# Other issue times for the sample-value, output-gate and S5-output loads of a hybrid decoder layer

**Trace summary.** How to read it: one execution, slowest core, us unless ns; L and a number is a source line. 1 busy time by engine, 2 the same in 40 slices (tenths; PEclk the granted TensorE clock), 3 DMA queues, 4 the chain that set the end, 5 groups by cost and what they waited for, 6 DMA issues and landing times.

```text
span 1205.8 us, 24116 instructions
## 1 busy us (share of the span) xinstructions
PE 1170.4 (97%) x9734; PEld 1126.8 (93%) x9734; DVE 815.8 (68%) x1493; ACT 509.3 (42%) x854; POOL 175.2 (15%) x145
## 2 busy tenths in 40 slices
PE   8999999999898999999999999999999999999996
PEld 8988889998788999998999999999999999999995
DVE  6995777557787557798627863686458743886556
ACT  5411212436756446665314541354125522554335
POOL 5210000100000244200210021001200120001453
PEclk9999999999899999999999999999999999999998
DMA  8431223528344410411372227222731265122512
GB/s 297 117 121 50 89 86 112 178 70 212 113 120 172 177 36 38 140 37 46 84 261 90 55 64 272 107 56 54 247 124 55 57 205 179 39 73 55 194 41 101
DMA packets 84815, 139.31 MB, mean 116 GB/s; under 512 B 26360, under 2 KB 52504, under 8 KB 84696
## 3 DMA queue, kind: packets, MB, share of 16 engines
q1 hardware_dynamic: 84704, 137.77, 35.5%
HBM read 97.89 MB, written 40.03 MB: 114 GB/s over the span
## 4 chain that ended last, share of the span: by engine, by line
PE 81%; DVE 12%; ACT 2%; issue 2%; DMA 2%; POOL 0%; SPq 0%; DVEq 0%; POOLq 0%; ACTq 0%
PE psum L1940 31%; PE psum L1912 15%; PE psum L1615 12%; PE psum L1634 6%; PE psum L2023 4%; PE psum L1692 4%; PE psum L1604 1%; DMA st<-in_xT 1%; DVE QK L2345 1%; PE psum L1819 1%; DVE R L2539 1%; PE psum L1745 1%; PE psum L1774 1%; DVE R L2745 1%; PE psum L1820 1%
## 5 line engine op out<-in xcount | busy, mean ns | idle before, releaser
L1940 PE MATMUL psum<-XH,wh 128*128 128x258 f32 x640 | 181.4, 284 | 2.2 <-ACT ub L1313 1.8
L1940 PE MATMUL psum<-XH,wl 128*128 128x258 f32 x640 | 181.1, 283 | 0.0
L1940 PE MATMUL psum<-TR,wh 128*128 128x258 f32 x640 | 181.0, 283 | 0.0
L1940 PE MATMUL psum<-XL,wh 128*128 128x258 f32 x640 | 180.0, 282 | 0.7 <-issue 0.7
L1563 POOL TENSOR_TENSOR wl<-raw,wh 128x512 fp32r<-128x512 f32 (+2 forms) x36 | 57.7, 1608 | 569.3 <-ACT wh L1262 558.6
L1940 PEld LDWEIGHTS psum<-XH,wh 128*128 128x128 f32 x640 | 121.0, 189 | 2.9 <-issue 2.9
L1912 PE MATMUL psum<-AH,wl 128*128 128x344 f32 x384 | 123.1, 321 | 0.0
L1912 PE MATMUL psum<-AL,wh 128*128 128x344 f32 x384 | 123.1, 321 | 0.0
L1912 PE MATMUL psum<-AH,wh 128*128 128x344 f32 x384 | 122.9, 320 | 0.0
L1940 PEld LDWEIGHTS psum<-XL,wh 128*128 128x128 f32 x640 | 121.5, 190 | 0.9 <-issue 0.9
L1940 PEld LDWEIGHTS psum<-XH,wl 128*128 128x128 f32 x640 | 120.9, 189 | 0.0
(11 more groups left out here) (402 smaller groups left out, 2803.0 us busy)
## 6 DMA issues: line engine op xcount, KB each, us to landing
raw<-in_w_up SPq DMA_DIRECT2D x44, 512.0 KB, 4.0
ub<-rscr SPq DMA_DIRECT2D x16, 516.0 KB, 4.5
rscr<-ub SPq DMA_DIRECT2D x16, 516.0 KB, 3.6
raw<-in_w_dn SPq DMA_DIRECT2D x32, 256.0 KB, 3.1
raw<-in_w_units SPq DMA_DIRECT2D x15, 512.0 KB, 5.0
fscr<-st SPq DMA_DIRECT2D x10, 516.0 KB, 3.0
R<-in_xT SPq DMA_DIRECT2D x8, 516.0 KB, 7.9
RS<-rscr SPq DMA_DIRECT2D x8, 516.0 KB, 4.6
```

Of the source, the lines that this page charges most:

```text
L1940: ins = nc.tensor.matmul(psum[:, bank, 0:QW], a[:, k * P:(k + 1) * P], x, start=(start and p_ == 0), stop=(stop and p_ == 2), skip_group_c ...
```

**Old kernel.**

- median of 3 runs: 1206.0 us
- profiled execution: 1207.56 us, span 1205.8 us
- TensorE matmul busy: 1170.4 us (97%)
- TensorE weight load busy: 1126.8 us (93%)
- VectorE busy: 815.8 us (68%)
- ScalarE busy: 509.3 us (42%)
- GpSimd busy: 175.2 us (15%)
- mean granted TensorE clock: 0.993
- chain that ended last: TensorE 81%, VectorE 12%, ScalarE 2%, issue 2%, DMA 2%

**Computes.**

```python
proj = x @ w_in[l]
q, fz, iv, g, u = jnp.split(proj, [D_HGRN, 2 * D_HGRN, 3 * D_HGRN, 4 * D_HGRN], axis=-1)
o_a, sa = hgrn2_mixer(q, fz, iv, g, lower_bounds[l], hgrn_norm_g[l], s_hgrn[l])
# HGRN2: S_t = diag(f_t) S_{t-1} + k_t v_t^T,  o_t = S_t^T q_t
#        o = rmsnorm(o) * norm_g * sigmoid(g)
o_b, sr, si = s5_mixer(u, ...)   # y = Re(C h) + D u;  y = gelu(y);  y * sigmoid(y @ w_glu)
mix = jnp.concatenate([o_a, o_b], axis=-1) @ w_out[l]
x = layer_norm(ALPHA * x + mix, ln1_g[l], ln1_b[l])
ff, nb = conv_ffn(x, w_up[l], conv_w[l], conv_b[l], w_down[l], buf[l])
x = layer_norm(ALPHA * x + ff, ln2_g[l], ln2_b[l])
```

**Change tried.** The load of VB for heads 1 to 3 leaves the `s0_load` step and becomes a step of its own (`vl`); the load of SG for the later heads leaves `hp_load` and becomes `gld`; the S5 output loads are split into two for the step `y` and two for the step `y2`. The strings of `SLOTS` say where the new steps stand.

```diff
--- before.py
+++ after.py
@@ -102,9 +102,9 @@
 ]
 SLOTS = [
     ("1 1", "2", "2", "2 load+ 1", "2 s0", "sig+ 2 vb", "2 a+ 1", "2 b+"),
-    ("2 kt", "1 kv 1", "1 o save 1", "1 ms0 1 load+ ms1", "1 s0 ms2 1", "1 vb sig+ f0 1", "1 f1 a+ 1 y", "f2 2 b+"),
-    ("1 kt x gelu0", "1 kv 1 gelu1", "1 o save gl0", "ms0 1 ms1 gelu2 load+ gl1 gelu3", "1 s0 gl2 ms2 q3 gl3", "1 sig+ f0 f1 f2 glu 2", "2 a+ vb 1", "1 b+"),
-    ("1 kt 1", "1 kv 1 mld0", "2 o save", "1 ms0 1 ms1 f0", "1 s0 1 ms2 mld1 f1 f2", "2 z out 2 zh 1 zl mld2 wload", "1 mix0 1 mix1", "1 ml0 vb ml1 mix2 1 ml2"),
+    ("2 kt", "1 kv 1 vl gld", "1 o save 1", "1 ms0 1 load+ ms1", "1 s0 ms2 1", "1 vb sig+ f0 1", "1 f1 a+ 1 y", "f2 2 b+"),
+    ("vl y2 1 kt x gelu0", "1 kv 1 gelu1 gld", "1 o save gl0", "ms0 1 ms1 gelu2 load+ gl1 gelu3", "1 s0 gl2 ms2 q3 gl3", "1 sig+ f0 f1 f2 glu 2", "2 a+ vb 1", "1 b+"),
+    ("1 kt 1 vl", "1 kv 1 mld0", "2 o save", "1 ms0 1 ms1 f0", "1 s0 1 ms2 mld1 f1 f2", "2 z out 2 zh 1 zl mld2 wload", "1 mix0 1 mix1", "1 ml0 vb ml1 mix2 1 ml2"),
 ]
 TAIL = "kt 1 kv 2 o save rload wh2 wl2 2 ms0 1 ms1 1 f30 m30 ms2 1 f31 l30 m31 f32 ahead p30 l31 m32 wh3 l32 p31 p32"
 
@@ -179,7 +179,13 @@
             o.append(({"h": "out_hi", "l": "out_lo"}[step[1]], int(step[2])))
         elif step == "y":
             before("unit", DIRECT[0] - 1)
-            o.extend([("y_load", c) for c in range(HEADS)])
+            o.extend([("y_load", c) for c in range(2)])
+        elif step == "y2":
+            o.extend([("y_load", c) for c in range(2, HEADS)])
+        elif step == "vl":
+            o.append(("v_load", h))
+        elif step == "gld":
+            o.append(("g_load", h + 1))
         elif step == "x":
             before("part", DIRECT[1], HEADS - 1)
         elif step[:4] == "gelu":
@@ -762,6 +768,16 @@
 
         @block.sync
         def _(sp):
+            def value_rows(c):
+                sp.dma_start(VB[:, :, :], vscr[:, c * P:(c + 1) * P].partition_broadcast(P)).then_inc(vb_in, 16)
+
+            def output_gate(c):
+                n = unit_of(2, c - 1)
+                if c >= 3:
+                    sp.wait_ge(o_full, NB * (c - 2))
+                sp.wait_ge(*stored(n % 3, n + 1))
+                sp.dma_start(SG[(c - 1) % 2][:, :], fscr[n - F_N]).then_inc(sg_in, 16)
+
             def load_weights(n, slot, src, width):
 
                 if not isinstance(n, int) or n >= 2:
@@ -857,12 +873,10 @@
                         if n not in DIRECT:
                             sp.wait_ge(*stored(n % 3, n + 1))
                             sp.dma_start(dst[c % 2][:, :], fscr[n - F_N]).then_inc(fq_in[c % 2], 16)
-                    if c:
-                        n = unit_of(2, c - 1)
-                        if c >= 3:
-                            sp.wait_ge(o_full, NB * (c - 2))
-                        sp.wait_ge(*stored(n % 3, n + 1))
-                        sp.dma_start(SG[(c - 1) % 2][:, :], fscr[n - F_N]).then_inc(sg_in, 16)
+                    if c == 1:
+                        output_gate(c)
+                elif kind == "g_load":
+                    output_gate(c)
                 elif kind == "values" and c == NC:
                     sp.wait_ge(*freed((kind, c, "")))
                     for j in range(4):
@@ -875,11 +889,12 @@
                         sp.wait_ge(hs_saved, 16 * c)
                         sp.wait_ge(*filled(("o", c - 1, "s")))
                     sp.dma_start(S0[:, :, :], s0[:, c].rearrange("b d e -> d b e")).then_inc(s0_in, 16)
-                    if c:
-                        sp.wait_ge(sn_ready, c)
-                    else:
+                    if c == 0:
                         sp.wait_ge(vs_out, 64)
-                    sp.dma_start(VB[:, :, :], vscr[:, c * P:(c + 1) * P].partition_broadcast(P)).then_inc(vb_in, 16)
+                        value_rows(c)
+                elif kind == "v_load":
+                    sp.wait_ge(sn_ready, c)
+                    value_rows(c)
                 elif kind == "save":
                     sp.wait_ge(sn_ready, c + 1)
                     sp.dma_start(hs[:, c].rearrange("b d e -> d b e"), S0[:, :, :]).then_inc(hs_saved, 16)
```

**Effect.** About level: a run takes 0.16% more time than it did.

The change made the kernel slightly slower: 1208.12 us, the median of 18 runs (1205.66 to 1209.7), beside 1206.06 us before, also of 18 runs; the ratio is 1.0016 with a 95% interval of 1.0008 to 1.0023. One disturbed execution of before, of 3711.2 us, is left out of the ratio.

What follows compares the result with a forecast made beforehand. Time could change only where engines wait for or are held up by transfers, chiefly TensorE at 312 to 320 us. Of 3.5 + 2 = 5.5 us, a third, about 2 us, was kept: 1206 - 2 = 1204 us, range 1199 to 1209 us.

Steps and rivals of the forecast that it cites:

- its own rival: The loss case: S5 burst holding up TensorE, or longer VectorE waits lowering the clock; about 1211 us, slower by over 0.3%: 0.18.
- the reason given for the gain: At 312 to 320 us, moving VB and SG ahead ends TensorE's stall; about 2 us of 5.5 us kept.
- its likeliest outcome, within 0.3%: Whole kernel: time changes by no more than 0.3% either way, given chance 0.48.
- the burst at 276 us: Around 276 us transfer engines are full but TensorE is busy all 4.00 us; relieving it brings nearly nothing.
- the stand at 317 us: Between 312 and 320 us TensorE stands 3.53 us mid-run, read as instruction fetch held up by traffic; early loads can end it.
- a third of 5.5 us: Share of head 2's stall and low clock counted as kept, about 2 us, since TensorE would then wait for VectorE.
- 2 us of low clock: Behind the stand, granted clock 0.74 from 320 us: 1 us lost, some 2 us with the slice after.
- The strongest way to the other side: S5 burst at 292 to 302 us or longer L1794 waits, old stand not won back: about 1211 us; slower chance 0.18.
- The second one: At L1794, the wait for VectorE grows past 3 us and lowers the clock in the TensorE-bound stretch behind.
- The price of about 5 us: Loss in the slower case: 3.5 us of stall and 2 us of clock more, giving about 1211 us.
- The first branch: From about 292 to 302 us, the second S5 load burst, with VB and SG behind it, holds up TensorE's fetch.

**Why the prediction was wrong on the sign, with the main cause in its own rival.**

The forecast was 1204 us, a gain of 2 us; the kernel lost 2.06 us (1208.12 against 1206.06 us). Its range of 1199 to 1209 us and its likeliest outcome, within 0.3%, hold the measured time, but by their width: the reason given for the gain was wrong.

The main cause: the change took a stand of 3.53 us away from TensorE at a place where VectorE set the pace, and the idle time came back as waits for VectorE and ScalarE between 332 and 339 us, after which the granted clock fell to 0.61 in a stretch that the later work does wait for. Groups of three equal matmuls there took 1.06 us instead of 0.63 us, VectorE waited 0.83 and 0.73 us for TensorE, and the stretch from the second transposes of K of head 2 to the first state update grew from 5.15 to 6.61 us. These 1.46 us are the largest part of the 2.2 us by which the profiled executions differ.

Point by point:

- The forecast said that the burst at 276 us costs nothing, and that the loads act only through waits. The first held: TensorE was busy 4.00 of 4.00 us there before and after. With the two loads for head 2 put back alone, and everything else of the change kept, the kernel took 1206.56 us, like the one before (ratio 0.9990 to 1.0011), though five of its eleven executions had a mean clock of 0.996 or more and the other six a median of 1207.6 us.
- It read the stand at 317 us, in the middle of a run of matmuls, as an instruction fetch held up by data traffic, and said that the early loads would end it. The stand went: 0.22 us are left. The reading is well supported, not proven. The instruction transfer seen from 318 to 319 us before is seen from 315 to 316 us after, with no other one from 309 us up to it in either trace. In the six traces where that run of matmuls stands, for 0.22 to 3.53 us, it goes on 2.2 to 2.5 us after such a transfer; in the repeat of the change, where it doesn't stand, the transfer is seen 3 us ahead of the same place. That the traffic held the transfer up is inferred from the move alone. The Trainium skill, page "Runtime: NRT & Kernel Launch", section "Instruction fetch mechanics", says that an engine's instructions are refilled in blocks of 16 KiB by transfers of its own. The trace agrees: the 78 instruction transfers of this queue moved 1.28 MB, 16.4 KB each. These are the transfers of before and after in those slices:

```profile
q1 hardware_dynamic: 86, 0.29, 71.8%
q8 instruction: 1, 0.02, 6.4%
```

```profile
q1 hardware_dynamic: 45, 0.12, 30.9%
q8 instruction: 1, 0.02, 6.8%
```

- The step that failed is the sum: a third of 5.5 us (3.5 us of stand and 2 us of low clock) was counted as kept. Nothing was. The forecast itself had the number that said so: VectorE was busy 3.93 of 4.00 us behind the stand and had waited 0.22 us for TensorE when its next level step came. At most those 0.22 us and what little else VectorE waited for TensorE could be won there; a share of the stand was taken without any row for it. The low clock was no cost there either: it fell in the same stretch, and by the granted 0.74 and 0.84 of the slices at 320 and 324 us it was (0.26 + 0.16) x 4 = 1.7 us of TensorE's time rather than 2 us.
- The strongest way to the other side was named with two branches. The second one, that the wait for VectorE at the transposes grows past 3 us and lowers the clock in the stretch behind it, is nearly what happened: TensorE waited 1.45 us for ScalarE and 1.87 us for VectorE there, 3.32 us in all, and the clock was low behind it. In the repeat of the change these waits were 0.43 and 1.87 us, and the clock fell to 0.85 and 0.73 all the same. The price of about 5 us was too high: 1.46 us were lost. The two slices of 4 us from 336 to 344 us were granted 0.96 and 0.61; at half rate that is (0.04 + 0.39) x 4 / 0.5 = 3.4 us at the lower level, so 1.7 us of TensorE's time. The first branch, that the second burst of S5 loads holds up TensorE between 292 and 302 us, finds no support: TensorE was busy 8.24 us of the twelve from 292 to 304 us after and 8.40 us before, and the two kernels of the next point have the same burst and are faster than the change.
- Two runs test the cause itself. The change with one more wait, which makes TensorE stand for 3.81 us at the old place, took 1204.5 us, 3.6 us less than the change. The change with 40 useless matmuls in the late waits kept its full clock from 332 to 344 us and took 1206.15 us, against 1207.8 us for the change beside it. Added waiting and added work each made it faster.
- What is not settled: the added wait brought more than the 1.75 us that its trace shows from the level-3 matmuls to the state update. Its trace also lacks the low clock at 300 to 308 us, ahead of the wait, which some traces show and others do not; how much of the 3.6 us that gave is open. Some executions of the change had a high mean clock and took 1203.74 to 1204.31 us, as little as the fastest of before (1204.11 us). With the early VB and SG loads alone the kernel took 1207.53 us, yet its one trace had the low clock at 320 to 328 us, where it cost little, and a full clock behind 0.45 and 1.87 us of waits at the transposes. So the place where the clock falls differs from run to run, and the 2 us are a typical loss, not a fixed one.

The Trainium skill, page "TensorE: Matmul & The Clock Gate", section "HAM oscillation — how this bites in real kernels", says that a wait of TensorE can make it start the next block of work at half rate. The trace of the change agrees: 1.06 us against 0.63 us for the same matmuls, right behind 3.32 us of waits.

**What to carry to other kernels.**

Before a stall of one engine is counted as a gain, look at which engine paces the stretch behind it: here a stand of TensorE where VectorE was busy 3.9 of 4.0 us was free, and removing it only moved the idle time. If the engine's clock depends on how busy it is, the place to which the idle time moves matters: put it ahead of work that nobody waits for, or fill it. A kernel that adds a wait, or useless work, at the suspected place tests this directly. Where single executions differ by more than the change does, look at all of them, and at their mean clocks, beside the median.

**What was not expected of the hardware.**

- The low clock at 300 to 308 us is not there in every execution of nearly the same program: from the level-2 to the level-3 matmuls of head 2 it takes 7.79 to 7.80 us in three traces and 9.20 to 10.73 us in five. That is up to 2.9 us between single executions, more than the change's effect.
- A long run of small matmuls can stand by itself: 192 matmuls of 128x32 in a row stood for 2.42 us with "issue" as the only reason, after the first 127. The transfer engines were busy 0.22 of the slice from 328 to 332 us, in which it began, and an instruction transfer is seen at 330.1 us, 2.65 us before the run goes on. So such a stand needs no heavy data traffic.
- Copies of ScalarE and VectorE were slower while TensorE worked beside them: the second copy of the S5 outputs into XH took 2.03 to 2.05 us in the three traces where TensorE stood and 2.25 to 2.32 us in the five where it was busy. What they share was not tried.
